# A decoder layer: projections and output projection interleaved with the steps of attention

## The edit

All of the first phase is now one list, the plan, which every engine's program walks through. Inside the attention of block gb, small pieces of filler work are placed after the value matmuls of the steps, spread in proportion to the cost of the steps: x transposes and q, k, v projections of block gb+1, the output projection of block gb-1, the spatial gate of gb. Only u and s (the Gelu projections) stand between attentions (and k, v of block 4, which starts the second sequence). The filler uses banks 2, 3 and 7 in turn; so the scores have only pair 0 (banks 0 and 1), except in the last block. ScalarE makes all copies of attention results out of PSUM; before, VectorE made those of 6 of the 8 blocks. w_in is loaded in five column blocks (u, s, v, q, k) in place of eight row blocks. The modulation is computed directly in its final layout, with its later parts in the attentions of block 0 and the stage ahead of block 1. Buffers change to suit: two qT, two catA, four vln, two gsv, smaller rope tables.

```diff
-        def scores(gb, h, kt):
+        def score(gb, h, kt):
             q0 = q0_of(gb, kt)
-            sb0 = (kt % 2) * 2
...
+            pair = pair_of(gb, kt)
+            sb0 = 2 * pair
...
+                p = prev_exp(gb, h, kt, 2 if gb == LAST and (h, kt) != (0, 0) else 1)
+                if p is not None:
+                    pe.wait_ge(sem("Pt"), at("Pt", p))
...
+    def pair_of(gb, kt):
+        return kt % 2 if gb == LAST else 0
...
+    def filler(gb):
+
+        out = []
+        nx = gb + 1 < NGB
+        kv = nx and gb + 1 != BATCH2
+        if nx:
+            out += [(("x", gb + 1, kc), 0.6) for kc in range(8)]
+        for tt in range(4):
+            if gb > 0:
+                out += [(("wo", gb - 1, tt, h, p), 0.87) for h in range(2) for p in range(2)]
+            if nx:
+                out += [(("q", gb + 1, tt, p), 0.87) for p in range(2)]
+            if gb > 0:
+                out += [(("lnB", gb - 1, tt), 0.0)]
+            out += [(("sv", gb, tt), 0.45)]
+            if kv:
+                out += [((kind, gb + 1, tt, p), 0.87) for kind in "kv" for p in range(2)]
+            if nx and tt > 0:
+                out += [(("qkT", gb + 1, tt - 1, w), 0.25) for w in range(2 if kv else 1)]
             if gb == 0:
...
+                out += [(("mod", N_EARLY + tt), 4.0 if tt < 2 else 2.5)]
...
+    def attention(gb):
...
+        weight = [0.17 + 0.85 * (512 - q0_of(gb, kt)) / 512 for kt in range(nkt)]
+        whole = 4 * sum(weight)
...
+                out += [("value", gb, h, kt)]
+                passed += weight[kt]
+                while work and spent + work[0][1] / 2 <= total * passed / whole:
+                    out += [work[0][0]]
+                    spent += work.pop(0)[1]
...
+        def value(gb, h, kt):
...
+            a = act.activation(out=Pt[n % 3][:, :, q0:512], in_=pairs[pair_of(gb, kt)][:, :, q0:512], func=AF.Exp, scale=0.125)
...
+            if h > 0 and kt == 0:
+                o_out(gb, h - 1, 1)
+                o_out(gb, h - 1, 2)
+            if kt == nkt_of(gb) - 1:
+                o_out(gb, h, 0)
...
+        for blk in (3, 4, 2, 0, 1):
+            up(pool.dma_start(out=w_in[:, :, blk * 512:(blk + 1) * 512],
+                              in_=win_d[:, blk * 512:(blk + 1) * 512].rearrange("(kc p) n -> p kc n", p=128)), "win%d" % blk, None, 16)
```

More of the change, by code:

```diff
@@ L189, in build @@
     ytmpB = sB("ytmpB", [128, D], F32)
+    smallB = sB("smallB", [128, 16], F32)
     esB.close()
[L194 to L197, removed]
-            if gb == 0:
[L199 to L231, removed]
@@ new lines, in between_blocks @@
+    def between_blocks(gb):
+        out = [("finA", gb - 1, 3)]
+        for j in range(4):
+            out += [("u", gb, j, 0), ("u", gb, j, 1)]
+            if j > 0:
+                out += [("sgB", gb, j - 1)]
+            out += [("s", gb, j, 0), ("s", gb, j, 1)]
+            if j == 0:
+                out += [("finB", gb - 1, 3)]
+        out += [("sgB", gb, 3)]
+        if gb == BATCH2:
+            for tt in range(4):
+                out += [(kind, gb, tt, p) for kind in "kv" for p in range(2)]
+                if tt > 0:
+                    out += [("qkT", gb, tt - 1, 1)]
+            out += [("qkT", gb, 3, 1)]
+        if gb == 1:
+            out += [("mod", N_EARLY + 4 + i) for i in range(4)]
+        out += [("ot", gb - 1, 3)]
+        return out
@@ new lines, in attention @@
+    def attention(gb):
+        nkt = nkt_of(gb)
+        work = filler(gb)
+        total = sum(cost for _, cost in work)
+        weight = [0.17 + 0.85 * (512 - q0_of(gb, kt)) / 512 for kt in range(nkt)]
+        whole = 4 * sum(weight)
+        out, spent, passed = [("score", gb, 0, 0)], 0.0, 0.0
+        work = list(work)
+        for h in range(4):
+            for kt in range(nkt):
+                if kt + 1 < nkt:
+                    out += [("score", gb, h, kt + 1)]
+                elif h < 3:
+                    out += [("score", gb, h + 1, 0)]
+                out += [("value", gb, h, kt)]
[4 more added lines that the diff above has]
+                if h > 0 and kt == 0:
+                    out += [("finA", gb, h - 1)]
+                if h > 0 and kt == min(2, nkt - 3):
+                    out += [("finB", gb, h - 1)]
+                if h > 0 and kt == min(5, nkt - 1):
+                    out += [("ot", gb, h - 1)]
+        return out + [item for item, _ in work]
@@ new lines, in build @@
+    plan = [("mod", jj) for jj in range(N_EARLY)]
+    plan += [("x", 0, kc) for kc in range(8)]
+    plan += [("u", 0, j, p) for j in range(4) for p in range(2)]
+    for tt in range(4):
+        if tt > 0:
+            plan += [("sgB", 0, tt - 1)]
+        plan += [("s", 0, tt, 0), ("s", 0, tt, 1)]
+    plan += [("sgB", 0, 3)]
+    plan += [("v", 0, tt, p) for tt in range(4) for p in range(2)]
+    for tt in range(4):
+        plan += [(kind, 0, tt, p) for kind in "qk" for p in range(2)]
+        if tt > 0:
+            plan += [("qkT", 0, tt - 1, w) for w in range(2)]
@@ L233, in order_b @@
+    plan += [("qkT", 0, 3, w) for w in range(2)]
+    for gb in range(NGB):
+        if gb > 0:
+            plan += between_blocks(gb)
+        plan += attention(gb)
+    plan += [("finA", LAST, 3), ("finB", LAST, 3), ("ot", LAST, 3)]
     def order_b(on_tr, on_ffn, on_y, on_ln):
@@ L267, in build, with is_gate, give @@
-    x_no = {g: i for i, g in enumerate(x_uses)}
+    def is_gate(jj):
+        return MOD_ORDER[jj] // 2 in (2, 5)
+    bank_no, before = {}, {}
+    last_on = {}
+    def give(g, bk):
+        bank_no[g] = bk
+        before[g] = last_on.get(bk)
+        last_on[bk] = g
+    turn = 0
+    inside_last = False
+    for it in plan:
+        kind = it[0]
+        if kind == "score" and it[1] == LAST:
+            inside_last = True
+        if kind in ("x", "sv", "ot", "qkT"):
+            gs_ = [it]
+        elif kind in ("u", "s", "q", "k", "v") and it[3] == 0:
+            gs_ = [it[:3]]
+        elif kind == "wo" and it[4] == 0:
+            gs_ = [it[:4]]
+        elif kind == "mod":
+            gs_ = [("mod", it[1], b) for b in range(2)] if is_gate(it[1]) else [("mod", it[1], 0)]
+        else:
+            continue
+        for g in gs_:
+            give(g, 7 if inside_last else (2, 3, 7)[turn % 3])
+            turn += 1
@@ L269, in build, with free, hT_last @@
+    pair1_users = [last_on.get(2), last_on.get(3)]
+    for n in range(8):
+        give(("wo", LAST, n // 2, n % 2), n % 4)
+    def free(g):
+        return {"x": "hT", "u": "uT", "s": "gsv", "q": "ropeq", "k": "ropek", "v": "V", "qkT": "qkTev",
+                "sv": "catsgu", "wo": "ywo", "ot": "catatt", "mod": "modev"}[g[0]], g
+    def hT_last(gb):
+        return {0: "k", BATCH2: "v"}.get(gb, "s"), gb, 3
     p_no = {}
[L270 to L273, removed]
+    for it in plan:
+        if it[0] == "value":
+            p_no[it[1:]] = len(p_no)
@@ L313, in tensor_program, with bank_for, mod @@
     def tensor_program():
         pe = nc.tensor
-        for jj in range(N_EARLY):
-            sidx, bk = jj % 2, jj % 2
+        def bank_for(g):
+            p = before[g]
+            if p is not None:
+                name, key = free(p)
+                pe.wait_ge(sem(name), at(name, key))
+            return banks[bank_no[g]]
+        def mod(jj):
+            sidx = jj % 2
             if jj == 0:
@@ L319, in tensor_program @@
                 pe.wait_ge(sem("const"), at("const"))
-            if jj >= 2:
-                pe.wait_ge(sem("modblk"), at("modblk", jj - 2))
+            if jj < N_EARLY:
+                src = lambda kc: stage[sidx][:, kc, :].rearrange("p (q n) -> p q n", n=128)
+            else:
+                src = lambda kc: late_stage(sidx, kc)
             pe.wait_ge(sem("ada%d" % sidx), at("ada%d" % sidx, jj))
-            for kc in range(8):
-                pe.matmul(banks[bk][0:2, :], cact[:, kc, :], stage[sidx][:, kc, :], start=(kc == 0), stop=False)
@@ L325, in tensor_program @@
[L325 to L353, removed]
@@ L417, in a2a @@
-        def a2a(gb):
-            for j in range(4):
-                g = ("u", gb, j, 0)
-                bank = bank_of_proj(g)
-                if j == 0:
-                    pe.wait_ge(sem("hT"), at("hT", ("x", gb, 7, 0)))
-                    if gb > 0:
-                        pe.wait_ge(sem("Pt"), at("Pt", (gb - 1, 3, nkt_of(gb - 1) - 1)))
-                for kc in range(8):
-                    mm = pe.matmul(bank[:, :], w_in[:, kc, 1536 + j * 128:1536 + (j + 1) * 128], hT[:, kc, :],
-                                   start=(kc == 0), stop=(kc == 7))
-                    if gb == 0 and j == 0:
-                        mm._wait_ge(sem("win%d" % kc), 16)
-                up(mm, "proj", g)
@@ new lines, in x, with u @@
+        def x(gb, kc):
+            bank = bank_for(("x", gb, kc))
+            for tt in range(4):
+                if kc == 0:
+                    pe.wait_ge(sem("xin%d" % tt), at("xin%d" % tt, ("a1", gb)))
```

(268 more changed lines are left out.)

790 lines of the change are left out of this document (276 added, 514 removed).

## What the kernel has to compute

```python
for l in range(DEPTH):                     # DEPTH = 1, x is (16, 2048, 1024)
    mod = c_act @ ada_w[l] + ada_b[l]      # shift, scale, gate, twice
    ...
    h = x * (1.0 + scale1) + shift1
    proj = h @ w_in[l]                     # 1024 -> q 512, k 512, v 512, u 512, s 512
    ...
    attn_out = _diff_attention(proj[..., :o1], proj[..., o1:o2], proj[..., o2:o3],
                               lam, lam_init, subln_g[l], cos, sin)
    sgu_out = _spatial_gating(jax.nn.gelu(proj[..., o3:], approximate=False),
                              sgu_ln_g[l], sgu_ln_b[l], sgu_w[l], sgu_b[l])
    mix = jnp.concatenate([attn_out, sgu_out], axis=-1) @ w_o[l]
    x = _layernorm(ALPHA * x + gate1 * mix, ln1_g[l], ln1_b[l])

    h2 = x * (1.0 + scale2) + shift2
    ffn = _swiglu(h2, w_gate[l], w_up[l], w_down[l])
    x = _layernorm(ALPHA * x + gate2 * ffn, ln2_g[l], ln2_b[l])
```

## Baseline

| what | value |
|---|---|
| time, median of 3 runs (lowest to highest) | 2061.35 us (2060.23 to 2062.85) |
| the profiled execution, its own time | 2061.36 us |
| its span, slowest of 8 cores | 2060.3 us |
| TensorE matmuls busy | 1822.9 us, 88% of the span |
| VectorE, ScalarE busy | 964.8 us, 638.0 us |
| TensorE busy in 0 to 120 us | 52.4 us |
| TensorE busy in 160 to 200 us, granted clock there | 27.9 us, 0.55 |
| TensorE busy in 560 to 600 us (attention) | 33.3 us |
| mean granted TensorE clock, slowest core | 0.940 |
| TensorE waits on L451 for VectorE (catT, L945) | 16.8 us, 8 times |
| first phase, about | 0 to 1,120 us |

### Profiler output for the unedited kernel

How to read it: one execution, slowest core, us unless ns; L and a number is a source line. 1 busy time by engine, 2 the same in 40 slices (tenths; PEclk the granted TensorE clock), 3 DMA queues, 4 the chain that set the end, 5 groups by cost and what they waited for, 6 DMA issues and landing times.

```text
span 2060.3 us, 28487 instructions; the slowest of 8 cores (2049.3 to 2060.3 us)
## 1 busy us (share of the span) xinstructions
PE 1822.9 (88%) x10344; PEld 899.6 (44%) x10344; DVE 964.8 (47%) x1955; ACT 638.0 (31%) x965; POOL 223.3 (11%) x211
## 2 busy tenths in 40 slices
PE   3397988889888788889877999999999999999998
PEld 1244444454444444354443444444444444444443
DVE  0144646557356666747346252443526253342625
ACT  0125154472753435373651111111111111111110
POOL 1210301101001111101312000000001000000101
PEclk7596989999999899999988999999999999999999
DMA  8972811112011111101897621120302011120201
GB/s 144 186 92 39 145 52 62 62 36 88 2 52 72 52 72 52 73 1 73 133 128 143 128 83 41 52 72 11 113 2 97 25 62 62 37 86 11 93 1 62
DMA packets 87384, 144.03 MB, mean 70 GB/s; under 512 B 21953, under 2 KB 57795, under 8 KB 87250
## 3 DMA queue, kind: packets, MB, share of 16 engines
q1 hardware_dynamic: 30978, 104.98, 15.0%
q0 software_dynamic: 56272, 37.23, 14.1%
HBM read 145.86 MB, written 33.55 MB: 87 GB/s over the span
## 4 chain that ended last, share of the span: by engine, by line
PE 70%; DVE 11%; ACT 6%; issue 5%; DMA 4%; POOL 3%; another core or an unknown queue 0%; DVEq 0%; ACTq 0%; SPq 0%; POOLq 0%
PE pair L592 15%; PE pair L597 15%; PE bank L609 15%; PE bank L506 5%; PE pair L438 5%; ACT P L729 5%; PE pair L413 3%; PE pair L484 3%; PE pair L427 3%; DMA w_in_sb<-w_in 2%; DMA kT<-ada_w 2%; POOL small L1119 2%; PE bank L399 1%; DVE small L879 1%; PE bank L559 1%
## 5 line engine op out<-in xcount | busy, mean ns | idle before, releaser
L592 PE MATMUL pair<-h2T,wg_sb 128*128 128x512 bf16 x1408 | 334.3, 380 | 5.2 <-DVE ytmp L869 5.2
L597 PE MATMUL pair<-h2T,wu_sb 128*128 128x512 bf16 x1408 | 333.9, 380 | 0.0
L1041 DVE TENSOR_TENSOR gT<-pair,sg 128x512 bf16<-128x512 f32 x176 | 121.0, 691 | 441.8 <-PE pair L597 441.8
L609 PE MATMUL bank<-wd_sb,gT 128*128 128x512 bf16 x1408 | 308.6, 379 | 0.0
L729 ACT ACTIVATE P<-pair 128x1024 bf16<-128x1024 f32 (+1 forms) x320 | 277.0, 895 | 84.3 <-PE pair L489 45.6
L774 ACT ACTIVATE sg<-pair 128x512 f32<-128x512 f32 x176 | 105.1, 597 | 559.0 <-PE pair L592 559.0
L506 PE MATMUL bank<-V,P 128*128 128x129 bf16 x2176 | 192.4, 231 | 52.3 <-ACT P L729 43.8
L438 PE MATMUL pair<-w_in_sb,hT 128*128 128x512 bf16 x1024 | 226.1, 379 | 3.8 <-DVE rtmp L909 3.8
L592 PEld LDWEIGHTS pair<-h2T,wg_sb 128*128 128x128 bf16 x1408 | 138.0, 98 | 172.5 <-issue 7.3
L597 PEld LDWEIGHTS pair<-h2T,wu_sb 128*128 128x128 bf16 x1408 | 138.2, 98 | 167.4 <-issue 2.2
L609 PEld LDWEIGHTS bank<-wd_sb,gT 128*128 128x128 bf16 x1408 | 137.8, 98 | 159.8
(11 more groups left out here) (126 smaller groups left out, 1652.8 us busy)
## 6 DMA issues: line engine op xcount, KB each, us to landing
xbuf<-x SPq DMA_DIRECT2D x64, 512.0 KB, 5.6
y<-xbuf SPq DMA_DIRECT2D x32, 512.0 KB, 2.7
xt<-y SPq DMA_DIRECT2D x32, 512.0 KB, 4.9
xr<-y SPq DMA_DIRECT2D x32, 512.0 KB, 3.6
y<-xr SPq DMA_DIRECT2D x32, 512.0 KB, 2.7
wg_sb<-w_gate POOLq DMA_DIRECT2D x11, 512.0 KB, 27.5
wu_sb<-w_up POOLq DMA_DIRECT2D x11, 512.0 KB, 30.7
wd_sb<-w_down POOLq DMA_DIRECT2D x11, 512.0 KB, 26.8
```

The costliest lines, as they stand in the source:

```text
L592: mm = pe.matmul(banks[bg][:, :], wg[f // 2][:, kc, (f % 2) * 128:(f % 2 + 1) * 128], h2T[:, kc, :], start=(kc == 0), stop=(kc == 7))
L597: mm = pe.matmul(banks[bu][:, :], wu[f // 2][:, kc, (f % 2) * 128:(f % 2 + 1) * 128], h2T[:, kc, :], start=(kc == 0), stop=(kc == 7))
L609: mm = pe.matmul(banks[bk][:, :], gT[:, f, tt * 128:(tt + 1) * 128], wd[f // 2][:, f % 2, half * 512:(half + 1) * 512], start=(f == 0), st ...
L1041: i = v.tensor_tensor(out=gT[:, f, :], in0=banks[2 * (f % 2) + 1][:, :], in1=sg[f % 2][:], op=ALU.mult)
```

## Expected

The prediction took TensorE to set the pace in the first 1,120 us. Its terms, 65 + 20 + 10 - 13 - 10 = 72 us, took 2061 us to 1989 us, range 1945 to 2045.

## On the chip

New time over old: 1.0446, so slower.

The changed kernel took 2154.6 us (median of four runs, 2150.33 to 2325.21) against 2061.0 us for the kernel before. One run in four of some kernels here was slow, with a lower clock on the cores of one die; from here on times and differences go by the other runs, 2152.1 us for the changed kernel, 91 us more than before. The ratio is 1.0446, 95% interval 1.0431 to 1.0460. The prediction was 1989 us, a change the other way.

The account below looks back on a forecast made before the run.

Parts of the forecast that it names:

- ScalarE's copies between exponentials lengthen the chain: Attention, long blocks: ScalarE's filler and head copies between exponentials lengthen the chain of score and exponential, costing 10 us.
- The way to the other side: Attention: in-order ScalarE puts copies ahead of exponentials, 256 single-buffered steps lose 0.5 us each, about 2094 us; chance of slower 0.11.
- The waits in attention and around it would go: Attention and projections, first 1,120 us: TensorE's waits fall inside other work, about 65 of 98 us to go.
- A start shorter by 20 us: Start: first projection needs a fifth of w_in, saving some 20 us, 13.9 us of them waits.
- The work itself stays: First phase: TensorE's work is unchanged; the projections of L438, 226.1 us, move into the attention steps.
- The clock would recover: A TensorE that stops less regains part of its granted clock (0.94 on average), an estimated 10 us.
- The single pair of score banks makes a chain of 1.6 us a step: Attention outside the last block: next score waits for this exponential, 1.6 us a step; 13 us lost in 64-step blocks.
- blocks of 48 steps, called about even: Attention blocks of 48 steps: 0.9 us of filler a step beside 1.0 us of attention, called about even with the chain.

## Looking back

### Why the prediction was wrong

The main cause of the measured outcome is the order in which ScalarE was given its work: each copy of a filler result stood ahead of the exponential of the next attention step. ScalarE kept to that order: ahead of such a copy it stood idle for 2.63 us, though for the last 1.9 us of them the exponential could have run. The copy waits for filler matmuls that TensorE runs only after the value matmuls, so a step with filler became score, values, filler, copy and exponential one after the other: 4.32 us in the attention of block 3, against 1.81 us for a step without filler beside it. With only that order turned round the same kernel took 1975.1 us in place of 2152.1, 177 us less, and 86 us less than the kernel before (2061.0 us).

- **ScalarE's copies between exponentials lengthen the chain, 10 us. This is the step that failed.** The prediction put a small lump on the copies, as if they were done whenever ScalarE had time. It did not follow what each copy waits for: not the 0.78 us of the copy is the cost, but the values and the filler ahead of it, which it draws into the chain. The way to the other side that the prediction named was this mechanism, but at 0.5 us a step (128 us in place of 23, for 2094 us) and at a low chance. It was worse than that: TensorE's waits for exponentials rose by 151 us (193.7 against 42.6), and the lower clock lengthened TensorE's own work. When ScalarE was reordered, the span gave back 117.3 us of idle and 57.2 us of busy time.
- **The waits in attention and around it would go, 65 of 98 us.** The 98 us hold 42.6 us of waits for exponentials, and those rose. The three waits around attention, 55.8 us in all, did nearly go: for the last normalized head from 19.6 to 1.5 us, for the query copies from 19.4 us to none, for VectorE's read of the spatial gate's result from 16.8 to 5.5 us. TensorE's idle time in the seven stages between attentions fell from 72.2 to 31.7 us. The very last head, which no later work covers, waits 12.4 us where it waited 7.6.
- **A start shorter by 20 us.** The first attention begins at 125.6 us in place of 161.4, but not for the reason given. TensorE's idle time ahead of it did not fall (71.0 to 76.1 us), and the wait for w_in only from 13.9 to 7.7 us. What fell is TensorE's own time for the modulation there, from 39.4 to 4.0 us (in part by the clock of that stretch, 0.98 in place of 0.76). Another part of the modulation now waits 16.3 us for its weights ahead of the attention of block 1.
- **The work itself stays.** It did not: TensorE's matmuls for the modulation take 24.4 us in place of 67.9 over the whole kernel. This gain of 43 us was in no term of the sum. Nor did all 226.1 us of the q, k, v and s projections move into the attentions: s, a quarter of them, stayed between.
- **The clock would recover, 10 us.** It did not: 0.938 on the slowest core against 0.940. TensorE's idle time in the attentions grew from 62.1 to 206.7 us, and in the stretch with most x transposes the granted clock stood at 0.50, the 1.2 GHz level. With the idle time down to 85.5 us the mean clock was 0.972. The Trainium skill, page "TensorE: Matmul & The Clock Gate", section "Loop structure matters more than you think", has it that a VectorE copy out of PSUM leaves TensorE's clock up when the next matmuls follow at once, and that a long wait for a DMA before each matmul brings it down. The trace agrees with the first half: the copies are the same in both orders, and in the attention of block 2 the clock is 1.00 with ScalarE reordered and 0.83 without. The waits here are not for DMA and are short, 1.87 us, and the clock fell with them too.
- **The single pair of score banks makes a chain of 1.6 us a step, 13 us lost in the blocks of 64 steps.** This was sized well. A step of the changed kernel without filler takes 1.60 us with TensorE at full clock (exponentials that start at 643.24 and 644.84 us) and 1.81 us at the lower one. After the reordering the attention of block 3 is 1.70 us a step (108.5 us in 64 steps) and holds 21.8 us of idle time where the kernel before had 9.4, 12.4 us more. Over all blocks waits for exponentials sum to 55.7 us, against 42.6 us with two pairs. One reading was off: blocks of 48 steps, called about even, are bound by TensorE on the prediction's own figures, 1.0 + 0.9 against 1.6 us, and the attention of block 2 took 1.91 us a step once reordered (91.7 us in 48).

That the reordered kernel's 1975.1 us lies near the forecast 1989 us is luck. The forecast got 62 of its 72 us from waits and 10 from the clock. The reordered kernel's span is 85.5 us shorter than before, but only 3.5 us of that are idle time: what is won in the stages, 34.6 us, is lost again in the attentions (23.4 us) and at both ends. The other 82.0 us are busy time: 44 us the lighter modulation, and about 38 us the rest, with the mean clock at 0.972 in place of 0.940.

The rival explanation, that the lack of a second pair of score banks was to blame, did not carry. With two pairs and one filler bank the kernel took 2368.7 us, and with the new ScalarE order as well 2259.0 us; the filler then waits for its one bank (50.3 us for rope's reads alone at one line). The Trainium skill, page "Perfetto Trace Analysis", section "Matmuls", advises that independent matmul groups rotate through different PSUM banks, so that one's copy overlaps the next one's matmuls. These two runs agree, though they changed the scores' banks along with the filler's. How much a second pair would give if banks were free stays open.

### What to carry to other kernels

When work is interleaved on TensorE, write down for each engine that serves it the order of its queue and what each entry waits for: a short copy put ahead of the instruction that the next step needs brings its whole wait into the loop, however idle the engine is. One list for all engines is a good start, but the consumer of step n's filler belongs behind the critical instruction of step n+1 in the consumer's own program. Nor does one list rule out deadlock: where transposes stand in it between the two halves of a matmul group that holds their bank, they wait for ever. When a kernel comes out near its forecast, add up idle and busy time by stage before taking the forecast's reasons as shown. Spend PSUM banks where a group would wait for its copy, not where a chain is already covered by other work.

### What the runs showed of the hardware

Idle time in TensorE cost twice here. With gaps of 1.87 us in most steps of 4.32 us, the granted clock stayed at 0.50 in the window of 520 to 560 us of the changed kernel, and the eight value matmuls of a step took 1.05 us in place of 0.63. The clock had fallen behind a first wait of 2.57 us, ahead of the score at 517.78 us. With ScalarE reordered, gaps of 0.2 to 0.7 us and steps of 1.6 to 1.7 us, it was 0.98 over that attention. I had counted the waits alone, when forecasting the copies' cost and when forecasting the reordering, and both times the clock added to the size.
